# Tables of later quarters and state matrices of a state-space stage, moved from VectorE to GpSimd

### Which function is being tuned?

```python
delta = jnp.exp(log_step)[:, None]
mag, ang = jnp.exp(ar * delta), ai * delta
lr, li = mag * jnp.cos(ang), mag * jnp.sin(ang)      # one factor per group and state
...
bu_r = jnp.einsum('blgc,gpc->blgp', ug, Bbr)
bu_i = jnp.einsum('blgc,gpc->blgp', ug, Bbi)
_, _, xr, xi = lax.associative_scan(combine, (a_r, a_i, bu_r, bu_i), axis=1)   # x[t] = (lr + i li) x[t-1] + bu[t]
y = einsum('gcp,blgp->blgc', C_re, xr) - einsum('gcp,blgp->blgc', C_im, xi)
y = y + D * u
g = jax.nn.gelu(y)
return g * jax.nn.sigmoid(g @ w_glu + b_glu)
```

### What does the change do?

GpSimd makes the state matrices of quarter 0, then the tables of quarters 1, 2 and 3, then the state matrices of quarters 1, 2 and 3. VectorE makes the table of quarter 0 alone, in the same steps at a quarter of the width. VectorE waits for a quarter's table ahead of `states` (tab_ready); TensorE waits for cm_ready as before. GpSimd's temporaries lie in the loaded parameters that are no longer needed.

```diff
...
 CODY = (6.28125, 0.0019350051879882812, 3.0199159819583e-07)
 
 
+POWERS_AT, TURN_AT = 68, 93
 CH, CD = 4, 256
 M_BANKS = 4
 M_SCALE, P_SCALE, V_SCALE = 2.0 ** 2, 2.0 ** 12, 2.0 ** 4
...
         Tm = sb("Tm", [P, GQ, LK])
         bank = [ctx.enter_context(nc.psum_tensor(f"bankB{i}", [P, 512], F32)) for i in range(4)]
         no_rows = sb("no_rows", [P, D // 4])
+        pool_tmp = [cnat.rearrange("p r a k -> p (r a k)"), bnat.rearrange("p r g c -> p (r g c)")]
+        pool_t, tab_ready = sem("s5_turn_pool"), sem("s5_later_tables")
 
         keys_t = sb("keysT", [P, KT, MEM])
         memory = Memory(dram, sb, sem, [vbank[:, i, :, :].rearrange("p k b -> p (k b)") for i in range(M_BANKS)], bank[0:2], keys_t, values_t, rooms, begun)
...
             pool.memset(no_rows[:, :], 0.0).then_inc(zeroed, 1)
             pool.memset(BZ[:, :, :], 0.0).then_inc(zeroed, 1)
             pool.memset(CZ[:, :, :], 0.0).then_inc(zeroed, 1)
+            steps = Chain(pool, pool_t)
+
+            def later_tables(q):
+                gr = slice(q * GQ, (q + 1) * GQ)
+                C, S = TC[:, gr, :], TS[:, gr, :]
+                steps.post(pool.memset(C[:, :, 0:1], 1.0))
+                steps.post(pool.memset(S[:, :, 0:1], 0.0))
+                steps.post(pool.tensor_copy(C[:, :, 1:2], u8[:, 0, gr].unsqueeze(2)))
+                steps.post(pool.tensor_copy(S[:, :, 1:2], u8[:, 1, gr].unsqueeze(2)))
+                steps.wait()
+                n = 1
+                while n < SBN:
+                    b_r, b_i = (bc(t[:, :, n], 2, n) for t in (C, S))
+                    a_r, a_i = C[:, :, 1:n + 1], S[:, :, 1:n + 1]
+                    x, y = (pool_tmp[i][:, 0:GQ * n].rearrange("p (g b) -> p g b", g=GQ) for i in range(2))
+                    for o, m, f in ((C, b_r, ALU.subtract), (S, b_i, ALU.add)):
+                        other = b_i if o is C else b_r
+                        steps.post(pool.tensor_tensor(x, a_r, m, ALU.mult))
+                        steps.post(pool.tensor_tensor(y, a_i, other, ALU.mult))
+                        steps.wait()
+                        steps.post(pool.tensor_tensor(o[:, :, n + 1:2 * n + 1], x, y, f))
+                        steps.wait()
+                    n *= 2
+                pool.tensor_scalar(S[S5P:], S[S5P:], -1.0, None, ALU.mult).then_inc(tab_ready, 1)
+                pool.wait_ge(tab_ready, q)
+
+            def state_matrices(q):
+                if q:
+                    pool.wait_ge(y_done, 2 * q)
+                o = CM[:, :, :].rearrange("p g (s c) -> p g s c", c=S5C)
+                d = pool_tmp[0][:, 0:GQ * LK].rearrange("p (g s c) -> p g s c", g=GQ, s=SBL)
+                for to, M, part in ((o, Cc, 0), (d, Cd, 1)):
+                    for gg in range(GQ):
+                        steps.post(pool.tensor_tensor(to[:, gg, :, :], bc(pw[:, part, 1:, q * GQ + gg], 2, S5C), bc(M[:, q * GQ + gg, :], 1, SBL), ALU.mult))
+                steps.wait()
+                pool.tensor_tensor(CM[:, :, :], CM[:, :, :], pool_tmp[0][:, 0:GQ * LK].rearrange("p (g k) -> p g k", g=GQ), ALU.add).then_inc(cm_ready, 1)
+                pool.wait_ge(cm_ready, q + 1)
+
+            pool.wait_ge(tr0, 2)
+            pool.wait_ge(s1, env["s5_powers"])
+            state_matrices(0)
+            pool.wait_ge(s1, env["s5_turn"])
+            for q in range(1, S5G // GQ):
+                later_tables(q)
+            for q in range(1, S5G // GQ):
+                state_matrices(q)
 
         @block.vector
         def _(dve):
...
                 x, y = (tmp[i][:, 0:n, 0:S5G] for i in range(2))
                 cmul(pw[:, 0, n + 1:2 * n + 1, :], pw[:, 1, n + 1:2 * n + 1, :], a[0], a[1], b[0], b[1], x, y)
                 n *= 2
+            assert ch.n == env["s5_powers"], ch.n
             for s in range(SBL):
                 do(dve.tensor_copy, pv[:, :, s, :], pw[:, :, SBL - 1 - s, :])
 
...
                 do(tt, u8[:, 0, :], W(X), W(X2), ALU.subtract)
                 do(dve.tensor_copy, u8[:, 1, :], W(K_))
                 n *= 2
-            do(dve.memset, TC[:, :, 0:1], 1.0)
-            do(dve.memset, TS[:, :, 0:1], 0.0)
-            do(dve.tensor_copy, TC[:, :, 1:2], u8[:, 0, :].unsqueeze(2))
-            do(dve.tensor_copy, TS[:, :, 1:2], u8[:, 1, :].unsqueeze(2))
+            assert ch.n == env["s5_turn"], ch.n
+            first = slice(0, GQ)
+            C0, S0 = TC[:, first, :], TS[:, first, :]
+            do(dve.memset, C0[:, :, 0:1], 1.0)
+            do(dve.memset, S0[:, :, 0:1], 0.0)
+            do(dve.tensor_copy, C0[:, :, 1:2], u8[:, 0, first].unsqueeze(2))
+            do(dve.tensor_copy, S0[:, :, 1:2], u8[:, 1, first].unsqueeze(2))
             n = 1
             while n < SBN:
-                b_r, b_i = (bc(t[:, :, n], 2, n) for t in (TC, TS))
-                x, y = (tmp[i][:, :, 0:n] for i in range(2))
-                cmul(TC[:, :, n + 1:2 * n + 1], TS[:, :, n + 1:2 * n + 1], TC[:, :, 1:n + 1], TS[:, :, 1:n + 1], b_r, b_i, x, y)
+                b_r, b_i = (bc(t[:, :, n], 2, n) for t in (C0, S0))
+                x, y = (tmp[i][:, first, 0:n] for i in range(2))
+                cmul(C0[:, :, n + 1:2 * n + 1], S0[:, :, n + 1:2 * n + 1], C0[:, :, 1:n + 1], S0[:, :, 1:n + 1], b_r, b_i, x, y)
                 n *= 2
-            do(ts, TS[hi], TS[hi], -1.0, None, ALU.mult)
+            do(ts, S0[hi], S0[hi], -1.0, None, ALU.mult)
             dve.wait_ge(zeroed, 3)
             dve.wait_ge(u_ld, 32)
             c2 = Chain(dve, dve_t)
...
             def input_matrices(q):
                 if q:
                     dve.wait_ge(mb_done, q)
-                    dve.wait_ge(cm_ready, q)
                 powers(q, MB[:, :, :], pv, Ba, Bb, SBL).then_inc(mb_ready, 1)
 
             def output_matrices(q):
...
                     dve.wait_ge(tm_done, q)
                 ts(BZ[:, :, (SBL - 1) * S5C:SBL * S5C], Ba[:, q * GQ:(q + 1) * GQ, :], 1.0, None, ALU.mult).then_inc(bz_ready, 1)
 
-            def state_matrices(q):
-                dve.wait_ge(cz_ready, q + 1)
-                powers(q, CM[:, :, :], pw[:, :, 1:, :], Cc, Cd, SBL).then_inc(cm_ready, 1)
-
             def states(q):
                 gr = slice(q * GQ, (q + 1) * GQ)
+                if q:
+                    dve.wait_ge(tab_ready, q)
                 dve.wait_ge(v_done, q + 1)
                 tt(z1, TC[:, gr, 0:SBN], vbank[:, :, 0, :], ALU.mult).then_inc(v_taken, 1)
                 tt(z2, TS[:, gr, 0:SBN], vbank[:, :, 1, :], ALU.mult).then_inc(v_taken, 1)
...
             dve.wait_ge(g_ld, 48)
             NQ = S5G // GQ
             for q in range(NQ):
-                state_matrices(q)
                 states(q)
                 direct(q)
                 if q < NQ - 1:
```

More of the change, by code:

```diff
@@ L2835, in program @@
 def program(nc, dram):
-    env = {"s5_marks": (4, 13)}
+    env = {"s5_marks": (4, 13), "s5_powers": POWERS_AT, "s5_turn": TURN_AT}
     with ExitStack() as ctx:
```

### What does the profiler show before the change?

How to read it: one execution, slowest core, us unless ns; L and a number is a source line. 1 busy time by engine, 2 the same in 40 slices (tenths; PEclk the granted TensorE clock), 3 DMA queues, 4 the chain that set the end, 5 groups by cost and what they waited for, 6 DMA issues and landing times. The chain is left out here.

```text
span 2306.7 us, 43298 instructions
## 1 busy us (share of the span) xinstructions
PE 2115.1 (92%) x15028; PEld 1200.6 (52%) x15029; DVE 1449.3 (63%) x2499; ACT 970.5 (42%) x1472; POOL 494.1 (21%) x378
## 2 busy tenths in 40 slices
PE   6999999999979897999999999759999999999990
PEld 3455564555548883455555555425555554555540
DVE  7566565665669874345444454577667777778853
ACT  5432532333331343221222222247566677767743
POOL 0022121121220000001011010133344444334423
PEclk9999999999989999999999999879999999999995
DMA  8101001002050135012121110179889999999948
GB/s 256 51 28 65 1 28 65 1 28 49 10 222 25 47 128 193 28 64 74 37 74 49 62 47 19 56 287 367 263 285 315 330 346 340 362 354 323 355 146 307
DMA packets 160845, 351.00 MB, mean 152 GB/s; under 512 B 29866, under 2 KB 40490, under 8 KB 160464
## 3 DMA queue, kind: packets, MB, share of 16 engines
q1 hardware_dynamic: 140416, 311.37, 37.1%
q0 software_dynamic: 19152, 33.74, 6.3%
q10 hardware_dynamic: 1152, 4.19, 0.5%
HBM read 299.94 MB, written 58.26 MB: 155 GB/s over the span
## 5 line engine op out<-in xcount | busy, mean ns | idle before, releaser
L2698 PE MATMUL bankE<-wgu,xT 128*64 128x512 f16 x3840 | 430.5, 380 | 2.6 <-DVE wgu L2595 1.5
L2698 PEld LDWEIGHTS bankE<-wgu,xT 128*64 128x64 f16 x3840 | 218.7, 110 | 202.0 <-issue 9.0
L111 PE MATMUL bankA<-main_room,hnT 128*128 128x512 f16 (+1 forms) x1536 | 302.3, 355 | 4.1 <-DVE main_room L646 4.1
L2595 DVE SCALAR_TENSOR_TENSOR wgu<-w_rows,wgu 128x2048 f16<-128x2048 f32 x128 | 284.9, 2285 | 30.8 <-ACT wgu L2449 30.8
L2399 POOL DMA_INDIRECT scratch_ybuf<-y,rows x80 | 169.1, 2114 | 399.3 <-DMA scratch_ybuf<-y,rows 235.7
L2449 ACT ACTIVATE wgu<-w_rows 128x2048 f16<-128x2048 f32 x128 | 235.3, 1904 | 31.8 <-issue 18.2
L2698 PE MATMUL bankE<-wd,hT 128*64 128x512 f16 x1920 | 225.2, 385 | 4.3 <-issue 3.4
L111 PEld LDWEIGHTS bankA<-main_room,hnT 128*128 128x128 f16 x1536 | 149.6, 98 | 147.9 <-issue 9.2
L2595 DVE SCALAR_TENSOR_TENSOR wd<-w_rows,wd 128x2048 f16<-128x2048 f32 x64 | 143.8, 2288 | 72.4 <-ACT wd L2449 71.7
L111 PE MATMUL bankA<-hnT,main_room 128*128 128x512 f16 x768 | 168.9, 381 | 8.9 <-issue 6.8
L111 PE MATMUL vbank<-w_probs,probsT 128*128 128x512 f16 x768 | 172.6, 382 | 0.0
(11 more groups left out here) (391 smaller groups left out, 2969.1 us busy)
## 6 DMA issues: line engine op xcount, KB each, us to landing
w_rows<-in_w_gate SPq DMA_DIRECT2D x64, 1024.0 KB
w_rows<-in_w_up SPq DMA_DIRECT2D x64, 1024.0 KB, 8.5
w_rows<-in_w_down SPq DMA_DIRECT2D x64, 1024.0 KB, 8.3
cat_t<-scratch_cat SPq DMA_DIRECT2D x16, 512.0 KB, 4.4
main_room<-in_x SPq DMA_DIRECT2D x16, 512.0 KB, 5.5
scratch_ybuf<-main_room SPq DMA_DIRECT2D x16, 512.0 KB, 2.6
out<-hf SPq DMA_DIRECT2D x16, 512.0 KB, 11.8
x_room<-in_x SPq DMA_DIRECT2D x3, 2048.0 KB
```

Source lines behind the costliest of these rows:

```text
L111: ins = pe.matmul(o, a[x][k], b[y][k], start=start and k == 0 and j == 0, stop=stop and k == n - 1 and j == 2)
L2595: dve.scalar_tensor_tensor(place(p, slot, 1), room(p), W_SCALE, place(p, slot, 0), ALU.mult, ALU.subtract).then_inc(done, 1)
L2698: ins = pe.matmul(o(half), tokens(x, k), rows(z, k, half), start=k == 0 and j == 0, stop=k == n - 1 and j == 2, skip_group_check=True)
```

### What were the times without the change?

| what | value |
|---|---|
| time, median of 3 runs | 2310.52 us (2306.17 to 2316.17) |
| profiled execution | 2308.54 us, span 2306.7 us |
| PE, DVE, ACT, POOL busy | 2115.1, 1449.3, 970.5, 494.1 us |
| 704 to 742 us: PE, DVE, POOL busy | 38.00, 36.26, 0.00 us |
| 765 to 790 us: PE, DVE, POOL busy | 22.24, 21.07, 0.00 us |

### What was predicted before the run?

TensorE, waiting in order for quarter 1's matrices, was taken as the bound: GpSimd's tables (87 us) and matrices (5) end 7 us late; with serialisation 27 us was taken, carried from 2311 to 2338 us, range 2317 to 2362.

### Faster or slower?

Run time went up by 0.55%.

The changed kernel takes 2323.69 us (median of 6 runs, 2321.90 to 2329.02) against 2313.18 us for the kernel before on the same chip: a ratio of 1.0055 by the means, which lie 12.6 us apart (the medians lie 10.5 us apart), with a 95% interval of 1.0037 to 1.0073, or 8.6 to 16.9 us slower. The profiled execution took 2327.79 us, its span 2326.0 us.

A forecast was written before the change was run, and what follows sets the result against it.

The forecast's parts named there:

- No gain from lighter setup: VectorE's setup ahead of TensorE's first S5 transposes: taking three quarters of the table away gains at most half a microsecond.
- A late chain on GpSimd that ends in the matrices of quarter 1: GpSimd from 703.6: three tables, 87 us, then first matrices, 5 us, end at 796; TensorE wants them at 789.2.
- 7 us of plain lateness: Matrices of quarter 1 ready on GpSimd at 796, 7 us late for TensorE, before the engines hinder each other.
- the forecast's own condition for no loss: Under 27 us a table on GpSimd, unstalled by VectorE: matrices arrive by 789, time stays 2311 us; within half a per cent 0.15.
- 8 us for waits, copies and the sign: In each quarter's table on GpSimd: these raise some 21 us of operations to about 29.
- The serialisation: GpSimd and VectorE hinder each other during the tables: fully serialised, 40 us or more late; 27 us taken in all.
- the forecast's middle outcome: Whole kernel: time within half a per cent of before, chance 0.15.

### Why was the forecast right, and where its sum was off?

**The main cause.** GpSimd makes the tables while the quarters run, and that makes the output products of quarter 1 late in two ways at once: the state matrices of that quarter wait behind three tables (ready at 802.24 us, TensorE idle for 9.29 us until then), and VectorE's own operations are held up meanwhile (the scans of a quarter 6.04 us in place of 2.44). By the estimate below the matrices would have been in time had VectorE not held GpSimd up, so both ways seem to go back to the two engines meeting, which the runs do not test by itself. Call the stage the time from TensorE's first transposes of quarter 0 to its first product behind S5, 119.2 us before. With the tables on GpSimd and the matrices on VectorE, so that only the second is left, it was 8.4 us longer; with the matrices on GpSimd and 90 us of fills ahead of them, so that mostly the first is left, 8.2 us; with both, as changed, 11.5 us; with the matrices alone on GpSimd, so that neither is left, 0.2 us and a ratio of 0.9985 (0.9968 to 1.0002). The two parts don't add up, because VectorE and GpSimd work in parallel towards the same product and the later one sets its start. Putting the matrices of quarter 1 ahead of the last table took the wait for GpSimd away and still did not help: the last table then ran against VectorE's matrices for the next quarter, TensorE waited 11.95 us for VectorE there in place of 2.76, and the stage was 12.1 us longer (2331.13 us, ratio 1.0063).

**No gain from lighter setup: right, though VectorE came less early.** The forecast was that VectorE, rid of three quarters of the table, would only arrive about 25 us early at a gate that TensorE's memory products and ScalarE hold. It was done with its setup at 738.7, 6.7 us ahead of the stage's opening, where before it was done 5.6 us behind it: 12 us earlier, not 25 (2.4 of them for the state matrices of quarter 0, which it made before), since its own table ran against GpSimd's first (a step on 512 columns took up to 1.42 us, and 0.69 before). Then it waited until TensorE's first result at 755.44; the opening of the stage came 66.0 us behind TensorE's first S5 product, and 65.9 before. The state matrices, forecast to lie off the path, lie off it: moving them alone changed the stage by 0.2 us.

**A late chain on GpSimd that ends in the matrices of quarter 1: right, but not late by itself.** The forecast put three tables at 87 us and the matrices behind them 7 us late before any contention. The tables took 89.7 us, but that has the contention in it. If each of a table's 53 steps is given the shortest time that it took in one of the three tables, an undisturbed table takes 25.7 us by this estimate, three of them 77.1, and the matrices 4.2 as in quarter 2. From 706.51 that ends at 787.8, 2.6 us ahead of the 790.4 at which TensorE would have wanted them. So the 7 us of plain lateness were wrong, and the forecast's own condition for no loss, under 27 us a table, was met but for VectorE. The 87 us were near the measured sum by luck. The forecast priced all six operations of a doubling step like one of 1.27 us on 512 columns; undisturbed, a sum of two full tensors takes that (1.28), but a product with a repeated operand, four of the six, 1.05. Its own 0.2 us an operation and 2.1 ns a column add up to 22.5 us a table, not 21; the shortest times add up to 20.4. Its 8 us for waits, copies and the sign were 5.3, of which the sign alone is 3.0. The start was 1.7 us later than the turn's end before, counted from the opening, because the first matrices on GpSimd held up VectorE's last setup steps (eight small copies took 2.80 us there and 1.69 before).

**The serialisation was mis-sized too.** The forecast took 20 us for it, half of VectorE's 35 to 40 us of work in the stretch, on top of the 7. Against the undisturbed estimate the three tables took 3.7, 2.2 and 6.7 us more and the matrices 1.8: 14.4 us, less the 2.6 us in hand. So the products of quarter 1 came 12.0 us late, not 27, and the contention made all of that. VectorE had less work that could collide: it was idle from 738.7 to 744.8 and nearly so to 755.44, and again from 776.9 to 783.35, and its operations with an input in PSUM kept their 1.22 us. The loss, 10.5 us by the medians and 12.6 by the means, is under half of the 27 forecast; 2323.69 us lies near the low end of the range of 2317 to 2362, and the interval of 0.37 to 0.73% does not tell the loss from the forecast's middle outcome, within half a per cent of before.

**The other half of the contention was missing.** The forecast priced contention only as GpSimd's delay. It also reaches TensorE through VectorE: had GpSimd been in time, about 8 us would have been lost all the same, as the run with the matrices back on VectorE shows. Its way to no loss asked only for tables under 27 us and a GpSimd that VectorE doesn't stall; the stall in the other direction was left out.

**What holds up what.** The Trainium skill, page "SBUF — State Buffer", section "Who interferes with whom", states it: "A DVE instruction with two SBUF inputs contends with a GpSimd instruction that reads SBUF, not with one that only writes it". The runs agree for both: the scan, with both inputs in SBUF, took 6.04 us beside GpSimd's products and sums and 2.44 beside its fills. The product with the vbank in PSUM, which has one input in SBUF, took 1.22 us at 783.35, beside GpSimd's products. But not every meeting costs VectorE. While GpSimd changed a sign from 793.03 to 796.12, which also reads SBUF, VectorE's first product took 1.88 us and its second the usual 1.21 (795.33). And it can be GpSimd that is held up: while VectorE made products of 1.22 us without delay from 763.69 on, two small copies on GpSimd took 0.96 and 1.19 us, where they took 0.19 and 0.18 in the first table:

```profile
764.00 0.96 POOL L1266 COPY TC<-u 128x4 f32<-128x4 f32 x1
764.90 1.19 POOL L1267 COPY TS<-u 128x4 f32<-128x4 f32 x1
```

What decides which of the two goes first was not tested.

**Not accounted for.** The profiled execution of the changed kernel is 6.7 us longer than that of before behind the stage too. The kernel with the matrices alone, which is not slower, has 2.8 us there, so part of this at least is variation between executions. All runs together do not ask for a second cause: they give 8.6 to 16.9 us, and the stage's 11.5 lies in that. What the rest is stays open.

### What carries over to other kernels?

Work that is moved to GpSimd beside a busy VectorE had two prices here: its own latency in GpSimd's order, itself stretched by VectorE, and the delay of VectorE operations with two inputs in SBUF that met it. Look for both on the path, since removing one may uncover the other. Before moving work off an engine, see which engine opens the next stage: here VectorE was done with its setup 12 us earlier and the stage opened no earlier.

### What did the runs show of the hardware that was not expected?

TensorE's clock was low behind the wait and did not come back at once. Windows of the kernel after (busy times and counts by engine, then the granted clock, DMA share and GB/s):

```profile
802.30:808.00 5.70, 5.66 (x26) 5.69 (x27) 5.60 (x17) 0.00 (x0) 0.00 (x0) 0.50 0.00 0
808.00:810.50 2.50, 2.50 (x24) 2.50 (x23) 1.32 (x3) 0.00 (x0) 0.00 (x0) 0.98 0.02 7
```

After 9.29 us without work the engine ran at 1.2 GHz (0.50) until 808, then at 2.4 GHz (0.98). The output products of quarter 1 took 8.18 us (802.34 to 810.52) where they took 5.36 before (789.18 to 794.54). The 2.8 us came back at once: the next transposes (811.40), which before waited 2.76 us for VectorE, did not wait for it.

On GpSimd the sign change of 64x1028 elements took 2.96 to 3.09 us; VectorE did four times the columns, 64x4112, in 2.30 us before.

Fills on GpSimd do hold up one kind of VectorE operation. In the run with fills ahead of the matrices the sorting copies of 128x512 (line 1432 there), with one input, took 1.57 us for two at 789.08 and 0.76 undisturbed, while the scans were not touched.
